# Stick-breaking attention on one core: TensorE runs the triangular passes of a prompt step ahead of the scores of the step two further on

## The chip, the core and the metric

The kernel runs on one core of a Trainium2 chip. The metric is the device time of one execution in microseconds (us), taken as the median of three runs. The engines are TensorE (PE, with its weight loads as PEld), VectorE (DVE), ScalarE (ACT), GpSimd (POOL) and SyncE (SP, which issues most of the transfers).

## What is computed

One inference step of a decoder of two layers, for 1024 prompt tokens and for 8 samples of 4 new tokens each. The change lies in the stick-breaking attention of the second layer (12 heads of 128):

```
z = einsum('bqhd,bkhd->bhqk', q, k) * HEAD_DIM ** -0.5 + bias
mask = kpos < qpos
log_beta = log_sigmoid(z)
log_rem = where(mask, log_beta - z, 0)
later = cumsum(log_rem, reverse=True) - log_rem      # over the keys behind this one
a = where(mask, exp(log_beta + later), 0)
out = einsum('bhqk,bkhd->bqhd', a, v)
```

The prompt group attends to itself. The samples attend to 2048 cached keys and values each, which lie in pages of 128 and are fetched by a page table.

## The kernel before, in words

`stick_phase` runs both groups in one stage. The prompt's part is cut into 144 **steps**. A step is one head, one half of the queries (chunk 0 or 1) and one block of 128 keys, from the last block to the first. A head has 12 steps: four for chunk 0, with n = 128, 256, 384 and 512 query columns, and eight for chunk 1, with n = 128, 256, 384, 512, 512, 512, 512 and 512. Where the block lies on the diagonal (the first four steps of either chunk) a small matmul adds the mask.

For step t the engines do the following. The letters after the line numbers are the names that the texts use.

- TensorE, `scores(t)`: k by q into `zbank[t % 2]` (L2125, two matmul records, since the operands are 4-byte floats), on the diagonal also the mask (L2130). It is called two steps ahead, in `step(t - 2)`.
- ScalarE, `evacuate(t)` (L1868, L1870): absolute value into `soft`, z itself into `z`; `log_part(t)` (L1876, L1878): exp, then ln, in `soft`.
- VectorE, `softplus(t)` (L1962): `spl`. ScalarE, `high(t)` (L1896): its rounded part `spl_hi`. VectorE, `low(t)` (L1971): the rest, `spl_lo`.
- TensorE, the triangular passes: `before_r` by `spl_hi` and `spl_lo` of step t-1 (L2152, L2154), then `suffix_r` by `spl_hi` (L2159) and by `spl_lo` (L2162) of step t, all into the one bank `cbank`, which holds the running sum over a chunk. The first step of a chunk has only the last two. The last pass raises the semaphore `tri`.
- VectorE, `exponent(t)` (L1980): z less `cbank` into `a`, which raises `tsub`. ScalarE (L1885): exp of `a`, which raises `ax`.
- TensorE, `values(t)` (L2141): v by `a` into `obank`, called in `step(t + 1)`, raises `pvd`. At the end of a chunk VectorE multiplies `obank` by the gate (`output`, L1991).

Each engine works through its own list in the order of `order`. Beside two steps (k = 0 to 63) stand the two halves of a unit of cached keys: VectorE turns 4 pages (L2012, two turns in each step), TensorE multiplies them (`unit`, L2178) and sorts the rows (`turned`, L2198); ScalarE copies the rows out (L1902). From k = 7 on, TensorE multiplies one page of values after each step (`page`, L2220), up to the last step but two. Every four units (k = 4, 8, ... on VectorE and ScalarE) the samples' own softplus passes through (L2055, L2059, L1906, L1908, L2067), and two units later their sums (L2205, L2207 on TensorE).

What the lists mean for a step: on VectorE, `step(t)` is the output of the step before if a chunk ended, a turn, `exponent(t)`, `softplus(t + 1)`, a turn, `low(t + 1)`. On ScalarE it is `log_part(t + 1)`, exp of `a`, `high(t + 1)`, `evacuate(t + 2)`:

```
                def step(t):
                    if t + 1 < NSTEP:
                        log_part(t + 1)
                    n = steps[t][4]
                    act.wait_ge(s["tsub"], t + 1)
                    act.activation(a[:, t % 3, 0:n], a[:, t % 3, 0:n], ACT.Exp).then_inc(s["ax"], 1)
                    if t + 1 < NSTEP:
                        high(t + 1)
                    if t + 2 < NSTEP:
                        evacuate(t + 2)
```

Of the kernel before, what the change touches and what calls it, by code (L numbers as in the profile page):

```python
# [1646 lines left out]
def stick_phase(nc, c, A, O, S, begun):  # L1647
# [21 lines left out]
    NSTEP = len(steps)  # L1669
# [30 lines left out]
    with ExitStack() as ctx:  # L1700
# [49 lines left out]
        with nc.Block() as block:  # L1750
# [367 lines left out]
            def _(pe):  # L2118
                def scores(t):
                    h, ch, kb, q0, n, diag, first, last = steps[t]  # L2120
                    if t >= 2:
                        pe.wait_ge(s["zev"], t - 1)
                    if first and ch == 0:
                        pe.wait_ge(hl[h % 2] if h else begun.scored, 32 * ((h + 1) // 2) if h else 32)
                    ins = pe.matmul(zbank[t % 2][:, 0:n], kh[:, h % 2, kb * P:(kb + 1) * P], qh[:, h % 2, q0:q0 + n],  # L2125
                                    start=True, stop=not diag, skip_group_check=True)
                    if diag:
                        if t == 0:
                            pe.wait_ge(s["tris"], 2)
                        ins = pe.matmul(zbank[t % 2][:, 0:P], ident_r[:, :], neg_r[:, :], start=False, stop=True,  # L2130
                                        skip_group_check=True)
                    ins.then_inc(s["zr"], 1)

                def values(t):
                    h, ch, kb, q0, n, diag, first, last = steps[t]
                    pe.wait_ge(s["ax"], t + 1)
                    if first and 2 * h + ch:
                        pe.wait_ge(s["oev"], 2 * h + ch)
                    if first and ch == 0:
                        pe.wait_ge(wl[h % 2] if h else begun.rest, 16 * ((h + 1) // 2) if h else 32)  # L2140
                    pe.matmul(obank[:, 512 - n:512], vh[:, h % 2, kb, :], a[:, t % 3, 0:n], start=first, stop=last,  # L2141
                              skip_group_check=True).then_inc(s["pvd"], 1)

                def step(t):
                    if t + 2 < NSTEP:
                        scores(t + 2)
                    if t:
                        pe.wait_ge(s["tsub"], t)
                    n, first, last = steps[t][4], steps[t][6], steps[t][7]
                    if t and not steps[t - 1][7]:  # L2150
                        m = steps[t - 1][4]
                        pe.matmul(cbank[:, 512 - m:512], before_r[:, :], spl_hi[:, (t - 1) % 3, 0:m], start=False,  # L2152
                                  stop=False, skip_group_check=True)
                        pe.matmul(cbank[:, 512 - m:512], before_r[:, :], spl_lo[:, (t - 1) % 3, 0:m], start=False,  # L2154
                                  stop=False, skip_group_check=True)
                    if t == 0:
                        pe.wait_ge(s["tris"], 4)
                    pe.wait_ge(s["sph"], t + 1)
                    pe.matmul(cbank[:, 512 - n:512], suffix_r[:, :], spl_hi[:, t % 3, 0:n], start=first, stop=False,  # L2159
                              skip_group_check=True)  # L2160
                    pe.wait_ge(s["spo"], t + 1)
                    pe.matmul(cbank[:, 512 - n:512], suffix_r[:, :], spl_lo[:, t % 3, 0:n], start=False, stop=False,  # L2162
                              skip_group_check=True).then_inc(s["tri"], 1)
                    if t:
                        values(t - 1)

# [87 lines left out]
                for e in order:  # L2254
                    if e[0] == "P":
                        step(e[1])
                    if e[0] == "K":
                        unit(e[1], e[2])
                    if e[0] == "T":
                        turned(e[1])  # L2260
                    if e[0] == "C":
                        sums(e[1])
                    if e[0] == "V":
                        page(e[1])
                    if e[0] == "S":
                        select(e[1])
                    if e[0] == "N":
                        new_tokens(e[1])
                    if e == ("P", NSTEP - 1):
                        values(NSTEP - 1)  # L2270
# [91 lines left out]
```

## Time and profile before

| | us |
|---|---|
| median of 3 runs | 2620.87 |
| lowest and highest | 2616.82, 2622.04 |
| the profiled execution | 2618.68 |
| span of its trace | 2617.0 |
| PE busy in the span | 2410.6 (92%) |
| DVE busy | 986.7 (38%) |
| ACT busy | 856.3 (33%) |

The span runs from the first to the last instruction of the trace; the profiled execution lasted 1.68 us longer. The granted clock of TensorE was 0.956 of full speed on average. Shares of the whole span say little here, since the stage that is changed takes about a quarter of it, from about 1734 to 2396 us.

### The profile page before, as it was taken

The numbers are of one execution on the slowest core, as the hardware profiler recorded it, in microseconds if no ns is written. First come the engines' busy times: TensorE is split into PE (matmuls) and PEld (weight loads), VectorE is DVE, ScalarE is ACT, GpSimd is POOL, SyncE is SP. The second block draws the span as 40 slices with busy tenths as digits, with TensorE's granted clock in tenths as the row PEclk, the third lists the DMA queues.
The fourth block names the chain that finished last, engine by engine and source line by source line (L and its number), as shares of the span: only waits on it lengthen the run. The fifth ranks groups of instructions, "written<-read, shape, count | busy, mean of one in ns | idle before, by whom it ended". The sixth has DMA issues, their size and how long they took to land. (4 is left out here: it accounts for less than half of the span.)

```text
span 2617.0 us, 42694 instructions
## 1 busy us (share of the span) xinstructions
PE 2410.6 (92%) x17253; PEld 2001.8 (76%) x17253; DVE 986.7 (38%) x1491; ACT 856.3 (33%) x1684; POOL 191.3 (7%) x377
## 2 busy tenths in 40 slices
PE   4689999998799779999999989879999999997999
PEld 4689999897588679999999989755555555554787
DVE  5421434204511131121112110467777777765211
ACT  4321121114300131111111001347676666766100
POOL 0000000111000000000001111121112111110000
PEclk7889999998899879999999999889999999999999
DMA  5332201204433332233323120758999999985431
GB/s 177 123 99 84 70 16 51 91 25 157 158 97 97 107 105 99 99 106 129 110 98 108 43 87 25 223 185 283 369 387 383 390 385 384 402 297 185 133 93 57
DMA packets 204062, 426.36 MB, mean 163 GB/s; under 512 B 23317, under 2 KB 116609, under 8 KB 203849
## 3 DMA queue, kind: packets, MB, share of 16 engines
q1 hardware_dynamic: 193561, 387.58, 42.1%
q0 software_dynamic: 10304, 36.05, 3.7%
q8 instruction: 136, 2.23, 0.4%
q14 instruction: 61, 0.50, 0.1%
HBM read 361.75 MB, written 62.37 MB: 162 GB/s over the span
## 5 line engine op out<-in xcount | busy, mean ns | idle before, releaser
L2012 DVE STREAM_TRANSPOSE ar_arena<-ar_arena 128x768 f32<-128x768 f32 x172 | 166.1, 967 | 0.0
L1470 ACT ACTIVATE i_stage<-i_bank 128x352 f32<-128x352 f32 x108 | 50.1, 465 | 348.1 <-PE i_bank L82 348.1
L2178 PEld LDWEIGHTS b_krow<-ar_arena,b_qd 128*32 128x32 f32 x3072 | 104.5, 111 | 69.4 <-issue 65.7
L80 PE MATMUL i_bank<-h_hT_hi,h_w_hi 128*128 128x352 f32 x432 | 141.0, 326 | 2.3 <-PEq L75 2.3
L80 PE MATMUL i_bank<-h_hT_hi,i_w_hi 128*128 128x352 f32 x432 | 141.1, 327 | 0.0
L2125 PE MATMUL b_zbank<-bf_qh,bf_kh 128*128 128x512 f32 (+3 forms) x288 | 132.8, 544 | 8.5 <-PEq L75 8.5
L82 PE MATMUL i_bank<-h_hT_hi,i_w_lo 128*128 128x352 f32 x432 | 140.2, 324 | 0.0
L82 PE MATMUL i_bank<-h_hT_hi,h_w_lo 128*128 128x352 f32 x432 | 139.8, 324 | 0.0
L2178 PE MATMUL b_krow<-ar_arena,b_qd 128*32 128x128 f32 x3072 | 139.6, 278 | 0.0
L81 PE MATMUL i_bank<-h_hT_lo,h_w_hi 128*128 128x352 f32 x432 | 139.5, 323 | 0.0
L81 PE MATMUL i_bank<-h_hT_lo,i_w_hi 128*128 128x352 f32 x432 | 139.3, 322 | 0.0
L1885 ACT ACTIVATE b_a<-b_a 128x512 f32<-128x512 f32 (+2 forms) x144 | 75.1, 522 | 170.0 <-DVE b_a L1980 170.0
L2125 PEld LDWEIGHTS b_zbank<-bf_qh,bf_kh 128*128 128x128 f32 x288 | 43.8, 191 | 110.9 <-issue 87.7
L80 PE MATMUL o_bank<-o_w_hi,ar_y_hi 128*128 128x512 f32 x280 | 112.5, 402 | 7.5 <-DVE o_w_lo L1340 7.5
L2141 PE MATMUL b_obank<-b_a,b_vh 128*128 128x512 f32 (+3 forms) x288 | 118.5, 493 | 0.6 <-ACT b_a L1885 0.6
L81 PE MATMUL o_bank<-o_w_lo,ar_y_hi 128*128 128x512 f32 x280 | 112.3, 401 | 0.0
L82 PE MATMUL o_bank<-o_w_hi,ar_y_lo 128*128 128x512 f32 x280 | 112.2, 401 | 0.0
L1980 DVE TENSOR_TENSOR b_a<-b_z,b_cbank 128x512 f32<-128x512 f32 (+2 forms) x144 | 76.8, 533 | 49.0 <-PE b_cbank L2162 48.7
L80 PE MATMUL p_bank<-h_hT_hi,h_w_hi 128*128 128x352 f32 x288 | 94.3, 328 | 0.0
L80 PE MATMUL p_bank<-h_hT_hi,p_w_hi 128*128 128x352 f32 x288 | 93.7, 325 | 0.0
L82 PE MATMUL p_bank<-h_hT_hi,h_w_lo 128*128 128x352 f32 x288 | 93.4, 324 | 0.0
L81 PE MATMUL p_bank<-h_hT_lo,h_w_hi 128*128 128x352 f32 x288 | 93.4, 324 | 0.0
(336 smaller groups left out, 5973.2 us busy)
## 6 DMA issues: line engine op xcount, KB each, us to landing
ar_arena<-in_cache_sb_k_dram SPq DMA_DIRECT2D x172, 384.0 KB
bf_vpage<-in_cache_sb_v_dram SPq DMA_DIRECT2D x78, 768.0 KB, 7.5
b_vpage<-in_cache_sb_v_dram SPq DMA_DIRECT2D x50, 768.0 KB, 7.8
l_w<-in_cache_sb_k_dram SPq DMA_DIRECT2D x84, 384.0 KB, 5.8
ar_arena<-scratch_yT SPq DMA_DIRECT2D x16, 1024.0 KB, 6.6
l_w<-in_w_in_sb_dram SPq DMA_DIRECT2D x8, 1536.0 KB
i_w<-in_w_in_sb_dram SPq DMA_DIRECT2D x8, 1536.0 KB
l_w<-in_w_out_dram SPq DMA_DIRECT2D x20, 512.0 KB, 7.1
```

Of the source, the lines that this page charges most:

```text
L80: pe.matmul(out, stat_hi, mov_hi, start=first, stop=False)
L81: pe.matmul(out, stat_hi, mov_lo, start=False, stop=False)
L82: return pe.matmul(out, stat_lo, mov_hi, start=False, stop=last)
L1470: act.activation(stage[:, b % 2, unit(n)], bank[(b % 2) * 3 + n][:, 0:TT], ACT.Silu if kind == "gate" else ACT.Copy).then_inc(s["evac"], 1)
L1885: act.activation(a[:, t % 3, 0:n], a[:, t % 3, 0:n], ACT.Exp).then_inc(s["ax"], 1)
L1980: dve.tensor_tensor(a[:, t % 3, 0:n], z[:, t % 3, 0:n], cbank[:, lo:512], ALU.subtract).then_inc(s["tsub"], 1)
L2012: dve.transpose(kt[u % 2][:, :, :, x * Q:(x + 1) * Q].rearrange("p h f j -> p (h f) j"), kraw[u % NK][:, x, :].rearrange("p (f j) -> p f j ...
L2125: ins = pe.matmul(zbank[t % 2][:, 0:n], kh[:, h % 2, kb * P:(kb + 1) * P], qh[:, h % 2, q0:q0 + n], start=True, stop=not diag, skip_group_ ...
L2141: pe.matmul(obank[:, 512 - n:512], vh[:, h % 2, kb, :], a[:, t % 3, 0:n], start=first, stop=last, skip_group_check=True).then_inc(s["pvd"], 1)
L2178: ins = pe.matmul(krow[pair * CT:(pair + 1) * CT, 0:P], qd[:, i % 2, at:at + CT], kt[u % 2][:, h, f, :], start=odd == 0 and f == 0, stop=o ...
```

## The change

In TensorE's part of `stick_phase` the call of `scores(t + 2)` moves from the head of `step(t)` to a place behind the four triangular passes and ahead of `values(t - 1)`. Nothing is added or taken away.

```diff
                 def step(t):
-                    if t + 2 < NSTEP:
-                        scores(t + 2)
                     if t:
                         pe.wait_ge(s["tsub"], t)
...
                     pe.wait_ge(s["spo"], t + 1)
                     pe.matmul(cbank[:, 512 - n:512], suffix_r[:, :], spl_lo[:, t % 3, 0:n], start=False, stop=False,
                               skip_group_check=True).then_inc(s["tri"], 1)
+                    if t + 2 < NSTEP:
+                        scores(t + 2)
                     if t:
                         values(t - 1)
```

The lines of TensorE's `step` below the place of the removed call stand two lines higher after the change (L2162 becomes L2160). VectorE, ScalarE, GpSimd and SyncE keep their instructions in the same order.

On TensorE, step 41 (the second of a chunk), from the page of values ahead of it to the values of step 40. Before:

```order
L2220 MATMUL b_vout<-bf_vpage,b_daw 32x512 x3
L2125 MATMUL b_zbank<-bf_qh,bf_kh 128x512
L2130 MATMUL b_zbank<-b_neg_r,b_ident_r 128x128
L2152 MATMUL b_cbank<-b_spl_hi,b_before_r 128x128
L2154 MATMUL b_cbank<-b_spl_lo,b_before_r 128x128
L2159 MATMUL b_cbank<-b_spl_hi,b_suffix_r 128x256
L2162 MATMUL b_cbank<-b_spl_lo,b_suffix_r 128x256
L2141 MATMUL b_obank<-b_a,b_vh 128x128
```

The same place of the changed kernel:

```order
L2220 MATMUL b_vout<-bf_vpage,b_daw 32x512 x3
L2150 MATMUL b_cbank<-b_spl_hi,b_before_r 128x128
L2152 MATMUL b_cbank<-b_spl_lo,b_before_r 128x128
L2157 MATMUL b_cbank<-b_spl_hi,b_suffix_r 128x256
L2160 MATMUL b_cbank<-b_spl_lo,b_suffix_r 128x256
L2125 MATMUL b_zbank<-bf_qh,bf_kh 128x512
L2130 MATMUL b_zbank<-b_neg_r,b_ident_r 128x128
L2141 MATMUL b_obank<-b_a,b_vh 128x128
```

The scores of step 43 (L2125, L2130) stood between the page and the passes; now they stand between the passes and the values.

On TensorE, step 43 (n = 512) and what follows it up to the next page. Before:

```order
L2125 MATMUL b_zbank<-bf_qh,bf_kh 128x512
L2152 MATMUL b_cbank<-b_spl_hi,b_before_r 128x384
L2154 MATMUL b_cbank<-b_spl_lo,b_before_r 128x384
L2159 MATMUL b_cbank<-b_spl_hi,b_suffix_r 128x512
L2162 MATMUL b_cbank<-b_spl_lo,b_suffix_r 128x512
L2141 MATMUL b_obank<-b_a,b_vh 128x384
L2178 MATMUL b_krow<-ar_arena,b_qd 32x128 x12
L2220 MATMUL b_vout<-b_vpage,b_daw 32x512 x3
```

Now:

```order
L2150 MATMUL b_cbank<-b_spl_hi,b_before_r 128x384
L2152 MATMUL b_cbank<-b_spl_lo,b_before_r 128x384
L2157 MATMUL b_cbank<-b_spl_hi,b_suffix_r 128x512
L2160 MATMUL b_cbank<-b_spl_lo,b_suffix_r 128x512
L2125 MATMUL b_zbank<-bf_qh,bf_kh 128x512
L2141 MATMUL b_obank<-b_a,b_vh 128x384
L2178 MATMUL b_krow<-ar_arena,b_qd 32x128 x12
L2220 MATMUL b_vout<-b_vpage,b_daw 32x512 x3
```

What TensorE still has to do once the last pass of step 43 is through is longer by the scores of step 45.

## Rows read from the trace of the kernel before

**Rows 1.** Busy time by stretch (us; x instructions), granted clock, DMA share, GB/s.

```profile
core 0: us, PE busy (x) PEld busy (x) DVE busy (x) ACT busy (x) POOL busy (x), PEclk, DMA share, GB/s
1796.00:2330.00 534.00, 523.16 (x6364) 303.54 (x6363) 408.48 (x657) 366.07 (x814) 87.18 (x210) 1.00 0.99 378
2330.00:2395.00 65.00, 60.26 (x299) 26.44 (x297) 35.76 (x61) 52.74 (x106) 3.60 (x9) 1.00 0.55 196
```

**Rows 2.** Groups by shape, 1738 to 2395: busy us, mean ns, idle us before.

```profile
L2162 PE MATMUL b_cbank<-b_spl_lo,b_suffix_r 128*128 128x512 f32 x72 | 30.7, 427 | 4.9 <-DVE b_spl_lo L1971 4.9
L2159 PE MATMUL b_cbank<-b_spl_hi,b_suffix_r 128*128 128x512 f32 x72 | 30.4, 422 | 7.6 <-ACT b_spl_hi L1896 7.6
L2162 PE MATMUL b_cbank<-b_spl_lo,b_suffix_r 128*128 128x384 f32 x24 | 9.7, 403 | 3.4 <-DVE b_spl_lo L1971 3.0
L2159 PE MATMUL b_cbank<-b_spl_hi,b_suffix_r 128*128 128x384 f32 x24 | 9.0, 377 | 3.9 <-ACT b_spl_hi L1896 3.8
```

**Rows 3.** In order of time, steps 40 and 41: start, length (us), instruction.

```profile
1925.04 1.07 PE L2141 MATMUL b_obank<-b_a,b_vh 128*128 128x512 f32 x2
...
1926.15 0.69 DVE L1991 TENSOR_TENSOR b_gh<-b_obank,b_gh 128x512 f32<-128x512 f32 x1 [2.59 <-PE b_obank L2141]
...
1927.65 0.25 DVE L1980 TENSOR_TENSOR b_a<-b_z,b_cbank 128x128 f32<-128x128 f32 x1
...
1928.19 1.13 PE L2125 MATMUL b_zbank<-bf_qh,bf_kh 128*128 128x512 f32 x2
...
1929.05 0.38 DVE L1971 TENSOR_TENSOR b_spl_lo<-b_spl,b_spl_hi 128x256 fp32r<-128x256 f32 x1
...
1929.21 0.28 PE L2152 MATMUL b_cbank<-b_spl_hi,b_before_r 128*128 128x128 f32 x1
...
1929.61 0.28 PE L2162 MATMUL b_cbank<-b_spl_lo,b_suffix_r 128*128 128x256 f32 x1
```

**Rows 4.** The same view, steps 42 and 43.

```profile
1936.38 0.52 DVE L1980 TENSOR_TENSOR b_a<-b_z,b_cbank 128x384 f32<-128x384 f32 x1
...
1938.07 0.67 ACT L1868 ACTIVATE b_soft<-b_zbank,c_rowb 128x512 f32<-128x512 f32 x1
1938.22 0.50 PE L2159 MATMUL b_cbank<-b_spl_hi,b_suffix_r 128*128 128x512 f32 x1 [0.21 <-ACT b_spl_hi L1896]
...
1939.02 0.50 PE L2162 MATMUL b_cbank<-b_spl_lo,b_suffix_r 128*128 128x512 f32 x1 [0.30 <-DVE b_spl_lo L1971]
```

**Rows 5.** The same view, TensorE: waits and prices at steps 2, 27, 123 and 135.

```profile
1748.74 0.44 PE L2159 MATMUL b_cbank<-b_spl_hi,b_suffix_r 128*128 128x384 f32 x1 [1.59 <-ACT b_spl_hi L1896]
...
1863.61 0.70 PE L2125 MATMUL b_zbank<-bf_qh,bf_kh 128*128 128x256 f32 x2
...
1864.21 0.39 PE L2152 MATMUL b_cbank<-b_spl_hi,b_before_r 128*128 128x384 f32 x1
...
2312.20 0.50 PE L2162 MATMUL b_cbank<-b_spl_lo,b_suffix_r 128*128 128x512 f32 x1 [0.30 <-DVE b_spl_lo L1971]
...
2362.58 0.50 PE L2159 MATMUL b_cbank<-b_spl_hi,b_suffix_r 128*128 128x512 f32 x1 [1.18 <-ACT b_spl_hi L1896]
```

**Rows 6.** The same view, TensorE, steps 141 and 142.

```profile
2384.05 1.12 PE L2125 MATMUL b_zbank<-bf_qh,bf_kh 128*128 128x512 f32 x2
...
2385.24 0.39 PE L2154 MATMUL b_cbank<-b_spl_lo,b_before_r 128*128 128x512 f32 x1
2385.47 0.40 PE L2159 MATMUL b_cbank<-b_spl_hi,b_suffix_r 128*128 128x512 f32 x1
...
2387.88 0.50 PE L2152 MATMUL b_cbank<-b_spl_hi,b_before_r 128*128 128x512 f32 x1
2388.22 0.39 PE L2154 MATMUL b_cbank<-b_spl_lo,b_before_r 128*128 128x512 f32 x1
```

**Rows 7.** Busy time by stretch, at the start of the stage.

```profile
1743.00:1749.50 6.50, 4.60 (x46) 3.13 (x43) 5.49 (x11) 4.95 (x11) 2.71 (x9) 0.98 0.97 332
1749.50:1754.00 4.50, 4.48 (x64) 3.61 (x65) 3.98 (x7) 3.72 (x10) 0.00 (x0) 0.62 1.03 378
```

## The prediction

> **What bounds the kernel now.** I read the busy time by stretch first. From 1796 to 2330 us, where cached keys and prompt steps run side by side, PE is busy for 523.16 of 534 us at the full clock, DVE for 408.48 and ACT for 366.07; in the last steps PE is busy for 60.26 of 65 us and ACT for 52.74 [rows 1]. The DMA share there is 0.99, yet no group of PE waits for a transfer, so data come in time. PE sets the pace, and what can be won or lost is its idle time, since the change leaves its work alone.
>
> The groups by shape say where that idle time is: ahead of the two passes that read the split softplus, 7.6 and 3.9 us ahead of L2159 and 4.9 and 3.4 us ahead of L2162, 19.8 us together in the whole stage [rows 2]. Those are waits for ACT's `spl_hi` and DVE's `spl_lo`. So there are places where a chain over DVE and ACT sets the pace. The question is what that chain starts from.
>
> The order of time answers it. In step 40, the first of a chunk, DVE stood idle for 2.59 us and started the output at 1926.15; it waits for the values of step 39 (L2141, from 1925.04), which TensorE runs after the passes of step 40 and, in both versions, after scores(42). Only then come a turn and `exponent(40)` at 1927.65, and `low(41)` from 1929.05 to 1929.43 [rows 3]. I call this chain V. It starts from `values`, not from `tri`. TensorE got to L2162 of step 41 at 1929.61, 0.18 later than needed [rows 3]. The chain falls further behind there, because the samples' softplus passes through DVE and ACT at that place, and at step 43 TensorE waits for it: 0.21 and 0.30 us ahead of the last two passes [rows 4].
>
> **The change, part by part.**
>
> *What moves.* Relative to the start of a step, the passes come earlier by the scores of step t+2, and the values stay where they are. Prices, start to start: scores with 512 columns and mask 1928.19 to 1929.21, 1.02 us [rows 3]; 256 columns and mask 1863.61 to 1864.21, 0.60 us [rows 5]; 512 columns without mask: from 2384.05 to the start of L2154 at 2385.24 less one pass of 0.23 (2385.47 less 2385.24), 0.96 us [rows 6]. For 128 and 384 columns with mask I take 0.38 and 0.81, by the same slope.
>
> *Where TensorE sets the pace (most steps).* Nothing: the same instructions in another order, and `tri` earlier, which DVE and ACT can't turn into anything as long as TensorE is the one that is waited for. Step to step, a pass now has scores(t+1) ahead of it since the last `tri`, where it had scores(t+2); both are mostly 512 wide.
>
> *In the second steps of chunks.* Chain V ends when it did, but TensorE arrives at L2162 1.02 us earlier. Where it arrived 0.18 us late it now waits some 0.84 us [rows 3]. In every other chunk the trace has about 1.8 us in place of 0.18, so nothing shows there.
>
> *In the steps after it.* `low(42)`, `low(43)` hang on chain V too, DVE and ACT being busy or waiting for each other, so `tri(43)` comes when it did. `scores(44)` in the new place would be done 0.96 us after `tri(42)`, far ahead of ACT's evacuation at 1938.07 [rows 4], so ACT gets no new wait.
>
> *At the hand-back.* This is the term that decides. When the chain lets TensorE go, at `tri(43)`, the kernel before had already run scores(45) under the wait; the changed one has not, and does so while it is the bound. So each hand-back costs the scores of the step two further on. It is won back only where the chain starts from a `tri`, which comes earlier by about as much.
>
> *Count.* The waits of steps 26 and 27 repeat every 24 steps up to step 123, five times (last: 2312.20) [rows 5]; each hands back ahead of the scores of a 256-column step: 5 x 0.60 = 3.0. The wait at step 43 stands at steps 19, 43, 67, 91 and 115; it hands back ahead of 512 columns: 5 x 0.96 = 4.8 [rows 4, 6]. Ahead of that, in the first 16 steps, hand-backs after steps 2 (a wait of 1.59 us [rows 5]), 6 and 15: 0.38 + 0.96 + 0.60 = 1.9, and 0.3 for two whose chain starts from `tri`. At the end, after step 135 (1.18 us of wait [rows 5]) 0.6, after 131 and 142 0.2 each: 1.0. The steps 11 and 3 of some heads have less than 0.3 us of slack today, and the scores that go in ahead of their passes shrink from 0.60 to less: six times some 0.15, 0.9. Sum: 3.0 + 4.8 + 1.9 + 0.3 + 1.0 + 0.9 = 11.9 us. Every wait that DVE or ACT loses in exchange lies on an engine that isn't the bound.
>
> *Neighbours.* After a page or a key unit, whose weights fill 32 columns, the first full-width matmul was L2125 and is now L2152. The first L2152 after a page takes 0.34 us (2387.88 to 2388.22) where one in a row of passes takes 0.23 [rows 6]: 0.11 more. L2125 stands behind a page in nearly all steps before, so its own part can't be told apart: if its 0.96 us hold the same 0.11, the move is free; if none, it costs 0.11 x 142 = 15.6 us. A lower end under nothing is excluded, since no load becomes shorter than the one that is now hidden behind L2162. I take 2 us, near the free end: the two records of L2125 take 0.96 where four passes of 512 columns would take 4 x 0.23 = 0.92 with four gaps between instructions instead of two, so part of a load is held in them. The Trainium skill, page "TensorE: Matmul & The Clock Gate", section "The mechanism", says that a weight load overlaps running matmuls only where their row groups differ, and its section "LDWEIGHTS" prices a load by its columns alone, 107 ns for 128; by that either first matmul pays the same, an estimate of nothing for the move instead of up to 15.6 us.
>
> *Sum.* 2618.68 + 11.9 + 2 = 2632.6 for the profiled execution. The median was 2.2 us above it, and single executions spread by more than that; I say 2633.
>
> **The rivals.**
>
> *No change (about 2621).* The hand-backs cost nothing if, in the later steps, TensorE finds slack of its own, that is, if the chain's end rather than TensorE keeps setting the pace after step 43. Against it: PE is busy for 98% of that stretch [rows 1] and waits only at those steps. For it: my terms are small (0.6 to 1 us each), and a tenth of a us of slack in DVE or ACT at twenty places eats several of them.
>
> *Faster (about 2600).* The passes are what ACT and DVE wait for; if the chain at the waiting steps starts from `tri` after all, it ends up to 1.02 us earlier and the waits ahead of L2159 and L2162 shrink. All of them are 19.8 us [rows 2]: 2620.87 less 19.8 = 2601. It decides from the point where the output of a chunk isn't the last to hold `exponent` back. Against it stands the 2.59 us of idle DVE ahead of L1991 [rows 3], which the change doesn't touch. For steps without an output it may hold in part.
>
> *Slower by more: the weight load (about 2647).* Every step pays the 0.11 us [rows 6]: 2633 less the 2 already counted, plus 15.6.
>
> *Slower by more: the clock (about 2650).* From 1743 to 1749.5 PE was busy for 4.60 of 6.5 us, and in the 4.5 us after it was granted 0.62, at times the lower level of 1.2 GHz instead of 2.4 [rows 7]. That loses 0.38 x 4.5 = 1.7 us. If each of the ten longer waits of the middle did this, 17 us would be added. Against it: the granted clock is 1.00 over the whole middle, today's waits included [rows 1], and they grow by 1 us or less each. The Trainium skill, same page, section "What's actually happening", has the clock drop after idleness; by that rule the same 17 us would follow, should the waits be long enough.
>
> **How the numbers follow.** The forecast 0.62, no change 0.18, faster 0.10, weight load 0.06, clock 0.04. 0.2% is 5.2 us, about what a measurement of this kernel can tell from no change. The forecast's own range is 2625 to 2638: half of the early and late terms either way, and a few us of the weight load. With its lower edge and the two dear cases, slower by over 0.2% is 0.70; no change with a little of the forecast is 0.20; faster 0.10. The range leaves out the faster case and the far ends: 2619 to 2642.
>
> **What would show each step.** In the changed trace: (1) the idle time ahead of the last two passes in the stage rises from 19.8 us to about 32 us, while PE's busy time is unchanged; (2) at step 41 and its like, L2160 waits for `spl_lo` by 0.8 us, where L2162 didn't wait; (3) the time from the start of the values of step 39 to the last pass of step 43 is within 0.3 us of today's 1939.02 - 1925.04 = 13.98; (4) from there to the same point in the next head it grows by about 1 us; (5) ACT has no new wait for `zbank`; (6) L2150 behind a page takes 0.34 us and L2125 behind L2160 less than 0.96; (7) the clock stays at 1.00 in the middle. I am wrong if the idle time ahead of the passes falls, which would mean that the chain starts from `tri`, or if the span grows while it stays, which points to the weight loads.

## The result: slower by 0.35%

The changed kernel takes 2632.02 us (median of 5 runs, 2623.99 to 2635.46), the kernel before 2620.87 us (2616.82 to 2623.95, 5 runs). The ratio is 1.0035, with a 95% interval of 1.0019 to 1.005. The forecast was 2633 us, with 0.70 on slower.

The profiled execution of the changed kernel is the one of 2632.02 us (span 2630.3); that of before took 2618.68 (span 2617.0). In all that follows, a step's end is taken as the start of the first TensorE instruction behind its passes. From the end of step 0 to that of step 143 the stage takes 654.43 us before and 667.68 after: 13.25 us more, which is all but 0.1 of the 13.34 between the two executions. Outside the stage nothing moved.

**The profile after.** First the busy time by stretch: all of the middle, then the two places at which the granted clock fell, each with the stretch ahead of it.

```profile
core 0: us, PE busy (x) PEld busy (x) DVE busy (x) ACT busy (x) POOL busy (x), PEclk, DMA share, GB/s
1810.00:2368.00 558.00, 544.60 (x6416) 310.34 (x6410) 414.64 (x668) 379.85 (x840) 88.39 (x215) 1.00 0.97 368
...
1788.00:1794.50 6.50, 5.04 (x69) 2.89 (x68) 4.99 (x8) 5.37 (x13) 2.99 (x8) 1.00 0.95 343
1794.50:1798.90 4.40, 4.40 (x32) 2.49 (x31) 2.33 (x5) 1.69 (x5) 0.00 (x0) 0.61 0.32 85
...
2368.00:2374.60 6.60, 4.76 (x22) 2.22 (x20) 3.09 (x6) 5.88 (x11) 0.00 (x0) 1.00 1.01 416
2374.60:2378.80 4.20, 4.20 (x15) 1.37 (x14) 3.02 (x5) 3.65 (x10) 0.00 (x0) 0.59 0.84 346
```

PE still sets the pace: 544.60 of 558 us at the full clock. Behind the waits near 1794 (step 11) and 2374 (step 135) TensorE ran for part of some 4 us at its lower level of 1.2 GHz. A mean of 0.61 over 4.40 us and of 0.59 over 4.20 loses 0.39 x 4.40 = 1.7 and 0.41 x 4.20 = 1.7 us. The kernel before had a fall at 1749.5 [rows 7] and another near 1774, and none at these two places. What the clock took from the stage is read from short stretches around each fall; the first of them holds the end of the lower clock with which the stage begins. Steps 0 to 28, before (with [rows 7] for the second fall):

```profile
1739.50:1870.13 130.63, 121.61 (x1464) 75.05 (x1463) 104.04 (x197) 86.94 (x195) 23.56 (x54) 0.96 0.85 298
...
1739.50:1744.50 5.00, 4.60 (x55) 3.44 (x54) 5.00 (x19) 1.67 (x4) 4.47 (x9) 0.63 0.99 253
...
1773.50:1778.00 4.50, 4.50 (x32) 2.71 (x31) 3.55 (x5) 2.01 (x4) 0.00 (x0) 0.62 0.27 91
```

The changed kernel, steps 0 to 28 (the fall at 1794.5 is shown above):

```profile
1739.39:1874.73 135.34, 124.63 (x1464) 76.88 (x1464) 104.32 (x197) 87.25 (x196) 23.67 (x54) 0.95 0.82 285
...
1739.39:1744.50 5.11, 5.11 (x56) 4.03 (x57) 5.11 (x19) 1.78 (x5) 4.58 (x9) 0.57 0.87 215
...
1750.00:1754.50 4.50, 4.50 (x66) 3.87 (x65) 3.98 (x12) 3.22 (x9) 0.00 (x0) 0.62 1.02 380
...
1774.00:1778.50 4.50, 4.50 (x12) 2.69 (x11) 3.76 (x6) 1.68 (x4) 0.00 (x0) 0.62 0.28 104
```

Before lost 0.37 x 5.00 + 2 x 0.38 x 4.50 = 5.3 us to the clock in the first part; the changed kernel lost 0.43 x 5.11 + 2 x 0.38 x 4.50 + 1.7 = 7.3 there and 1.7 at the end. Of the 13.25 us more, then, about 3.7 are clock and 9.5 are order. Each loss counts the lower clock as if TensorE never waited in it, so this split is an estimate; a second execution, further on, comes out 1 us from it.

The groups by shape, 1738 to 2405 us, answer to [rows 2] (busy us, mean ns, idle us before):

```profile
L2160 PE MATMUL b_cbank<-b_spl_lo,b_suffix_r 128*128 128x512 f32 x71 | 30.3, 426 | 4.4 <-DVE b_spl_lo L1971 4.3
L2157 PE MATMUL b_cbank<-b_spl_hi,b_suffix_r 128*128 128x512 f32 x71 | 30.0, 423 | 7.3 <-ACT b_spl_hi L1896 7.1
L2160 PE MATMUL b_cbank<-b_spl_lo,b_suffix_r 128*128 128x384 f32 x24 | 9.7, 403 | 1.3 <-DVE b_spl_lo L1971 1.1
...
L2157 PE MATMUL b_cbank<-b_spl_hi,b_suffix_r 128*128 128x384 f32 x24 | 8.6, 356 | 3.4 <-ACT b_spl_hi L1896 3.3
L2157 PE MATMUL b_cbank<-b_spl_hi,b_suffix_r 128*128 128x256 f32 x24 | 8.6, 358 | 1.7 <-ACT b_spl_hi L1896 0.6
L2160 PE MATMUL b_cbank<-b_spl_lo,b_suffix_r 128*128 128x256 f32 x24 | 8.1, 338 | 4.3 <-DVE b_spl_lo L1971 4.2
L2157 PE MATMUL b_cbank<-b_spl_hi,b_suffix_r 128*128 128x128 f32 x24 | 8.1, 336 | 3.9 <-ACT b_spl_hi L1896 3.9
```

The four groups of [rows 2] went from 19.8 us to 4.4 + 7.3 + 1.3 + 3.4 = 16.4; the 256-column L2160, which had no wait, now has 4.3. All groups of the two passes together went from 21.6 to 26.3. The idle column rose by 5 us, far less than the stage. The order of time shows why. These are steps 40 to 44 of the changed kernel, as [rows 3, 4, 6] showed them before (start, length, instruction):

```profile
1930.38 1.07 PE L2141 MATMUL b_obank<-b_a,b_vh 128*128 128x512 f32 x2
...
1931.49 0.69 DVE L1991 TENSOR_TENSOR b_gh<-b_obank,b_gh 128x512 f32<-128x512 f32 x1 [3.13 <-PE b_obank L2141]
...
1933.52 0.33 PE L2150 MATMUL b_cbank<-b_spl_hi,b_before_r 128*128 128x128 f32 x1
...
1934.07 0.38 PE L2157 MATMUL b_cbank<-b_spl_hi,b_suffix_r 128*128 128x256 f32 x1
...
1934.38 0.38 DVE L1971 TENSOR_TENSOR b_spl_lo<-b_spl,b_spl_hi 128x256 fp32r<-128x256 f32 x1
...
1934.82 0.39 PE L2160 MATMUL b_cbank<-b_spl_lo,b_suffix_r 128*128 128x256 f32 x1 [0.36 <-DVE b_spl_lo L1971]
1935.04 1.02 PE L2125 MATMUL b_zbank<-bf_qh,bf_kh 128*128 128x512 f32 x2
...
1935.96 0.43 PE L2141 MATMUL b_obank<-b_a,b_vh 128*128 128x128 f32 x2
...
1943.55 0.49 PE L2157 MATMUL b_cbank<-b_spl_hi,b_suffix_r 128*128 128x512 f32 x1 [0.20 <-ACT b_spl_hi L1896]
1944.35 0.50 PE L2160 MATMUL b_cbank<-b_spl_lo,b_suffix_r 128*128 128x512 f32 x1 [0.30 <-DVE b_spl_lo L1971]
1944.68 1.02 PE L2125 MATMUL b_zbank<-bf_qh,bf_kh 128*128 128x512 f32 x2
1945.54 0.81 PE L2141 MATMUL b_obank<-b_a,b_vh 128*128 128x384 f32 x2
1948.14 0.50 PE L2150 MATMUL b_cbank<-b_spl_hi,b_before_r 128*128 128x512 f32 x1
1948.48 0.39 PE L2152 MATMUL b_cbank<-b_spl_lo,b_before_r 128*128 128x512 f32 x1
```

Three readings. At step 41 the four passes take 1934.82 - 1933.52 = 1.30 us from first to last, where they took 1929.61 - 1929.21 = 0.40 [rows 3]; that is the scores' time, turned into waiting. The profile calls only 0.36 of it idle, because a pass that waits has a longer record than one that streams (L2160 0.39 us here, L2162 0.28 before). From the start of the values of step 39 to the last pass of step 43 it is 1944.35 - 1930.38 = 13.97 us, before 13.98: chain V did not shorten. And behind that pass TensorE now runs the scores of step 45, 1945.54 - 1944.68 = 0.86 us, which before it had behind it.

The last passes of the steps that hand back, further on (steps 51, 67 and 123): first before, then after.

```profile
1978.06 0.50 PE L2162 MATMUL b_cbank<-b_spl_lo,b_suffix_r 128*128 128x512 f32 x1 [0.31 <-DVE b_spl_lo L1971]
...
2050.99 0.51 PE L2162 MATMUL b_cbank<-b_spl_lo,b_suffix_r 128*128 128x512 f32 x1 [0.29 <-DVE b_spl_lo L1971]
```

```profile
1984.27 0.50 PE L2160 MATMUL b_cbank<-b_spl_lo,b_suffix_r 128*128 128x512 f32 x1 [0.30 <-DVE b_spl_lo L1971]
...
2057.94 0.50 PE L2160 MATMUL b_cbank<-b_spl_lo,b_suffix_r 128*128 128x512 f32 x1 [0.30 <-DVE b_spl_lo L1971]
...
2322.97 0.50 PE L2160 MATMUL b_cbank<-b_spl_lo,b_suffix_r 128*128 128x512 f32 x1 [0.30 <-DVE b_spl_lo L1971]
```

From step 43 to 51 it was 1978.06 - 1939.02 [rows 4] = 39.04 us and is 1984.27 - 1944.35 = 39.92, 0.88 more. From 51 to 67, 72.93 became 73.67, 0.74 more. From 43 to 123 it was 2312.20 [rows 5] - 1939.02 = 373.18 and is 378.62, 5.44 more. So the loss comes evenly, a pair of hand-backs at a time.

### The profile page after: what moved, and what is told of

The parts are those of the page before. It is cut to its first block and busy times, and to the rows that moved or that the text cites. A ratio compares the mean times of both kernels' runs of the same rounds, so it can differ in the third digit from the quotient of the medians.

```text
span 2630.3 us, 42694 instructions
## 1 busy us (share of the span) xinstructions
PE 2419.0 (92%) x17253; PEld 2006.0 (76%) x17253; DVE 988.2 (38%) x1491; ACT 857.0 (33%) x1684; POOL 191.4 (7%) x377
## 5 line engine op out<-in xcount | busy, mean ns | idle before, releaser
L2125 PE MATMUL b_zbank<-bf_qh,bf_kh 128*128 128x512 f32 (+3 forms) x288 | 120.1, 499 | 8.5 <-PEq L75 8.5
L82 PE MATMUL p_bank<-h_hT_hi,p_w_lo 128*128 128x352 f32 x288 | 93.4, 324 | 0.0
L81 PE MATMUL p_bank<-h_hT_lo,p_w_hi 128*128 128x352 f32 x288 | 92.9, 322 | 0.0
```

The lines of the kernel that those rows point to most:

```text
L81: pe.matmul(out, stat_hi, mov_lo, start=False, stop=False)
L82: return pe.matmul(out, stat_lo, mov_hi, start=False, stop=last)
```

## The experiments

Their interest is in the middle of the stage: from the end of step 28 to that of step 124, 446.04 us before and 451.99 after, at a granted clock of 1.00 in all but one kernel. It holds eight hand-backs. The table gives it for all kernels, with the parts ahead of it and behind it. "Lost" is what the granted clock took from that part, (1 - clock) x length, read from short stretches around each fall as above. It came to 9.0 and 3.4 us in two executions of the changed kernel, so differences in the outer parts are taken net of it.

| kernel | steps 0 to 28 (lost) | 28 to 124 (lost) | 124 to 143 (lost) | ratio to before, 95% |
|---|---|---|---|---|
| before | 130.63 (5.3) | 446.04 | 77.76 | 1 |
| changed | 135.34 (7.3) | 451.99 | 80.35 (1.7) | 1.0035, 1.0019 to 1.005 |
| changed, second profile | 132.25 (3.4) | 451.93 | 78.93 | 1.004, 1.0028 to 1.0052 |
| values before scores | 132.29 (6.7) | 443.25 | 77.36 | 0.9997, 0.9988 to 1.0006 |
| ten steps changed | 132.37 (5.4) | 456.55 (5.1) | 77.77 | 1.0053, 1.004 to 1.0065 |
| all but those ten | 134.00 (6.9) | 446.99 | 78.94 | 1.0014, 1.0005 to 1.0022 |
| values first at a turnover | 129.81 (7.4) | 437.77 | 76.28 | 0.9954, 0.994 to 0.9968 |
| output late | 125.13 (3.4) | 435.35 | 77.85 (1.7) | 0.9939, 0.9925 to 0.9952 |
| output late, changed order | 133.11 (8.3) | 436.43 | 77.42 (1.7) | 0.9946, 0.9933 to 0.996 |
| output and samples late | 123.83 (3.4) | 432.47 | 77.27 | 0.9926, 0.9912 to 0.9939 |

The theory: chain V, from values through the output, sets when the passes of the waiting steps can run, and each hand-back costs the scores that no longer stand ahead of it. The rivals were those of the prediction, and one that came with the result: that ACT, with its scores later, is starved for `zbank`.

**Only the ten steps.** `scores(t + 2)` moves behind the passes at the ten steps of the middle that hand back, and nowhere else. Theory: the whole loss, from 10 steps of 144.

```diff
+                    late = t % 24 in (3, 19) and 16 < t < 128
-                    if t + 2 < NSTEP:
+                    if t + 2 < NSTEP and not late:
                         scores(t + 2)
...
+                    if t + 2 < NSTEP and late:
+                        scores(t + 2)
                     if t:
                         values(t - 1)
```

> The scores stand behind the passes only in ten steps (19, 27, 43, 51, 67, 75, 91, 99, 115, 123), those at which the chain over VectorE and ScalarE hands the pace back to TensorE; everywhere else as before. Hand-back theory: the ten cost what they cost in the changed kernel, about 0.9 us each for steps 19, 43, ... and 0.6 for 27, 51, ..., 7 to 8 us together, about 2628. Rival (the other order costs a little in every step, weights or neighbours): 10 of 142 steps, under 1 us, about 2621.5.

Measured: 2634.99 us against 2621.33, where I had expected 2628. Ten steps cost as much as the whole change, or more: the intervals of the two ratios overlap. At the six hand-backs without a fall of the clock the next end comes 0.85 to 0.87 us late ahead of 512 columns and 0.54 ahead of 256, and most other steps of the middle are as before to 0.02 us; 5 x 0.86 + 5 x 0.54 is 7.0 us for the ten. The rest is the clock, which this experiment was not meant to touch: it fell behind four of the ten waits, those of steps 27, 43, 75 and 91, where the next end comes 2.16, 2.50, 2.00 and 2.40 us late; less the hand-back that is 1.62, 1.64, 1.46 and 1.54, together 6.3 us. Step 43, by stretch and in order of time:

```profile
1932.00:1944.30 12.30, 10.90 (x150) 5.97 (x139) 10.72 (x19) 9.36 (x20) 2.92 (x8) 1.00 1.03 406
1944.30:1949.00 4.70, 4.70 (x35) 2.12 (x33) 3.48 (x6) 3.82 (x8) 0.58 (x1) 0.64 1.01 406
```

```profile
1943.09 0.49 PE L2160 MATMUL b_cbank<-b_spl_hi,b_suffix_r 128*128 128x512 f32 x1 [0.64 <-ACT b_spl_hi L1896]
1943.89 0.50 PE L2163 MATMUL b_cbank<-b_spl_lo,b_suffix_r 128*128 128x512 f32 x1 [0.31 <-DVE b_spl_lo L1971]
1944.23 1.61 PE L2125 MATMUL b_zbank<-bf_qh,bf_kh 128*128 128x512 f32 x2
1945.64 1.48 PE L2141 MATMUL b_obank<-b_a,b_vh 128*128 128x384 f32 x2
```

The scores take 1945.64 - 1944.23 = 1.41 us here against 0.86 in the changed kernel. There the wait is spread over steps 41 and 43; here steps 41 and 42 run their scores ahead as before, and all of it stands ahead of one step's passes (0.64 us ahead of L2160 against 0.20). So it matters too how a wait is spread.

**All but those ten.** The same condition, inverted:

```diff
+                    late = not (t % 24 in (3, 19) and 16 < t < 128)
```

> The counterpart: the scores stand behind the passes in every step but those ten. Hand-back theory: the 7 to 8 us of the middle are gone; what stays is what the start and the end of the stage cost, 4 to 6 us with the two falls of the clock, about 2625; in the trace the time from step 28 to step 124 is within 1 us of that of the kernel before. Rival (a small cost in every step): 132 of 142 steps keep it, about 2631.

Measured: 2624.38 us against 2621.33, and 0.95 us in the middle. With 132 of 142 calls of `scores` in the new order the middle has lost nearly nothing, so there the change costs only at hand-backs. This ends the weight load as a rival: 93% of the calls have the new neighbours. The changed kernel itself says the same: from the first instruction behind the scores and values of one step to that of the next, 74 of the 96 steps of the middle take what they took before, to 0.03 us. What is left of the 0.14% (3.7 us) is at the start and the end, where the hand-backs of steps 2, 6, 15 and 135 are still in the new order: net of the clock 134.00 - 6.9 = 127.1 against 130.63 - 5.3 = 125.3, so 1.8 us, and 1.2 at the end.

**The changed kernel again,** for a second profile:

> The changed kernel once more, for a second profile and more times: 2628 to 2634. If the two falls of the granted clock (after the passes of step 11 and of step 135) follow from the longer waits ahead of them, they stand at the same steps; if they are chance, elsewhere or absent. The shift of the middle (step 28 to step 124 about 6 us longer than before) is the same in either case.

Measured: 2630.77 us (2626.95 to 2637.47), a ratio of 1.004 (1.0028 to 1.0052). The middle is 5.89 us longer than before's where the first profile had 5.95. At steps 11 and 135 the clock did not fall this time, nor near step 6; the two stretches that lost are the last two rows:

```profile
1795.10:1799.50 4.40, 4.40 (x37) 2.50 (x35) 2.34 (x5) 2.52 (x7) 0.00 (x0) 1.00 0.33 91
...
2373.50:2377.00 3.50, 3.50 (x17) 1.63 (x17) 2.81 (x5) 2.98 (x9) 0.00 (x0) 1.00 0.96 395
...
1741.45:1745.50 4.05, 4.05 (x50) 3.01 (x51) 4.05 (x16) 0.87 (x4) 3.70 (x6) 0.58 1.05 256
1751.00:1755.50 4.50, 4.16 (x63) 3.14 (x62) 4.02 (x8) 4.04 (x11) 0.00 (x0) 0.62 0.98 352
```

The stage is 663.11 us long, 8.7 more than before, with 0.42 x 4.05 + 0.38 x 4.50 = 3.4 us lost to the clock against 5.3: net of it 10.6 us more, where the first profile had 9.5. So the cost of the order is the same in both executions to about 1 us over the stage, and to 0.1 us in the middle, where the clock was full; the falls come and go around it.

**Values before scores.** The passes stay early, but the values come right behind them, ahead of the scores. If chain V starts from the values, this gives it back what the scores behind a hand-back cost. The edit is shown against the changed kernel.

```diff
                               skip_group_check=True).then_inc(s["tri"], 1)
-                    if t + 2 < NSTEP:
-                        scores(t + 2)
                     if t:
                         values(t - 1)
+                    if t + 2 < NSTEP:
+                        scores(t + 2)
```

> The changed kernel with values(t-1) ahead of scores(t+2), so both tri and the values come early. Hand-back theory: chain V starts 0.76 us earlier (scores of 384 columns with mask) and each hand-back costs 0.96 or 0.6, so the middle comes out within 1 us of the kernel before; the whole at 2621 to 2625. Rival (the order itself costs): still about 2631. Second rival: the scores are now so late (about 1.8 us behind tri) that ScalarE's evacuation waits for them; then ScalarE shows waits for zbank and the time is above 2632.

Measured: 2621.08 us, no change against before. The middle is 443.25 us, 2.8 below before, where I had expected it within 1: read from behind the scores and values of one step to the same place of the next, 52 of its 96 steps are 0.04 to 0.08 us shorter, which I had not counted and which no run here took apart. So the passes ahead of the scores are no loss as such; only with the values behind the scores are they. In the whole stage ACT was starved for `zbank` just once, for 1.0 us, although its scores came later than in any other kernel:

```profile
1776.74 0.69 ACT L1868 ACTIVATE b_soft<-b_zbank,c_rowb 128x512 f32<-128x512 f32 x1 [1.03 <-PE b_zbank L2125]
```

In the changed kernel no wait of ACT ended with `zbank`. That rival falls.

**Values first at a turnover.** The order of before, but in the first step of a chunk the values of the last chunk's end go ahead of scores and passes, so that chain V starts about 1 us earlier.

```diff
+                    turn_over = t > 0 and steps[t - 1][7]
+                    if turn_over:
+                        values(t - 1)
                     if t + 2 < NSTEP:
                         scores(t + 2)
...
-                    if t:
+                    if t and not turn_over:
                         values(t - 1)
```

> The kernel before, but in the first step of each chunk (23 steps) the values of the step before run ahead of everything else, ahead of the scores too; scores stay early. Hand-back theory: chain V starts about 1 us earlier (scores of 384 columns with mask 0.8 and two short passes 0.2), the waits at the last two passes of the steps after it shrink by up to 1 us at each of some 13 places, and nothing is handed back later: 2607 to 2613, faster than both. Rival (the chain starts from tri, not from the values): no change, 2621.

Measured: 2608.62 us against 2621.53, as expected; the middle is 8.27 us shorter. Values of step 39, scores behind them, and the output:

```profile
1920.53 1.13 PE L2141 MATMUL b_obank<-b_a,b_vh 128*128 128x512 f32 x2
...
1921.69 0.69 DVE L1991 TENSOR_TENSOR b_gh<-b_obank,b_gh 128x512 f32<-128x512 f32 x1 [1.61 <-PE b_obank L2141]
```

DVE's wait for the values is 1.61 us in place of 2.59 [rows 3] and of 3.13 in the changed kernel. Moving the start of the chain moves the stage, which is what the theory says and what a chain from `tri` would not do.

**The output taken off the chain.** If DVE, first in its queue, holds `exponent` and `low` back by waiting for the values, then the output can simply come last in the step.

```diff
                 def step(t):
                     u, x = t // 2 + 1, t % 2 * 2
-                    if t and steps[t - 1][7]:
-                        output(t - 1)
...
                     if t + 1 < NSTEP:
                         low(t + 1)
+                    if t and steps[t - 1][7]:
+                        output(t - 1)
```

> The kernel before, but VectorE does the output of a chunk at the end of its step, behind low(t+1), so exponent, softplus and low no longer stand behind the values. Hand-back theory: chain V is gone, and most of the 20 us of waits ahead of the passes with it, except where ScalarE's sample softplus holds VectorE up: 2606 to 2614. Rival (the output is not what holds the chain): 2621. If the values of the next step now wait for the output, it is slower, above 2623.

Measured: 2605.4 us against 2621.53, just below the range that I gave. DVE at step 40:

```profile
1919.06 0.29 DVE L1980 TENSOR_TENSOR b_a<-b_z,b_cbank 128x128 f32<-128x128 f32 x1 [0.80 <-PE b_cbank L2162]
...
1920.80 0.68 DVE L1991 TENSOR_TENSOR b_gh<-b_obank,b_gh 128x512 f32<-128x512 f32 x1
```

`exponent(40)` now follows its own pass, and the output waits for nothing. Chain V is gone.

**The same with the order of the changed kernel.** This is the sharpest test: the change is made, but the chain that it was said to hurt is not there.

> The same move of the output in the changed kernel. Hand-back theory: the change costs because the chain starts from the values and not from tri; without the output in the chain it costs nothing, so this is within 4 us of the run with the output late in the old order. Rival (the order itself costs in every step): 11 us above that run.

Measured: 2608.15 us. The middle is 436.43 us, against 435.35 in the order of before: the change costs 1.08 us there, where with chain V it cost 5.95. What is left goes with waits that TensorE still has there, six of at most 0.3 us in this kernel; that they belong to the samples' chain is argued, not shown. In the first 28 steps the order still costs 133.11 - 8.3 = 124.8 against 125.13 - 3.4 = 121.7, some 3.1 us net of the clock, about what it costs there with chain V. That I can't explain by chain V; the work of the first steps has other waits, which no run here took apart. That the same move costs 5.95 us in the middle or 1.08, depending on where DVE does one multiplication per chunk, shows the mechanism for the middle.

**The samples off the chain too.** Beside its waits for TensorE's passes, what DVE waits for longest in "output late" is ACT's part of the samples' softplus:

```profile
1927.50 0.56 DVE L2067 SCALAR_TENSOR_TENSOR b_dsp<-b_dz,b_dx 128x384 f32<-128x384 f32 x1 [1.54 <-ACT b_dx L1908]
```

So DVE's half of it is held back to the end of the prompt step that follows in the order of work. The output stays late as in the run above; the edit shows only what is new.

```diff
+                held = []
                 for e in order:
                     if e[0] == "P":
                         step(e[1])
+                        if held:
+                            sample_softplus(held.pop())
...
                     if e[0] == "E":
-                        sample_softplus(e[1])
+                        held.append(e[1])
```

> The output late on VectorE, the scores early as before, and VectorE's part of the samples' softplus (L2067) one step later too, so that VectorE doesn't stand still for ScalarE in steps 26, 42, ... Hand-back theory: what is left of the waits in the middle (steps 26, 27, 42, 43 and their like) goes, another 0.5 to 1 us at ten places beyond the kernel with the output late (2605.4): 2597 to 2602, faster than all others. Rival (those waits come from ScalarE's own load there): no better than 2604 to 2607. If the samples' sums on TensorE (L2205) now wait for GpSimd, it is slower than 2606.

Measured: 2599.52 us (2597.0 to 2603.61) against 2619.48, a ratio of 0.9926 (0.9912 to 0.9939). The same addition, and PE in the stage's middle:

```profile
1929.11 0.55 DVE L2067 SCALAR_TENSOR_TENSOR b_dsp<-b_dz,b_dx 128x384 f32<-128x384 f32 x1
```

```profile
1796.00:2322.00 526.00, 524.53 (x6407) 307.61 (x6406) 417.45 (x662) 372.68 (x826) 81.12 (x210) 1.00 1.00 387
```

PE is idle for 1.5 us of 526, where it was for 10.8 of 534 [rows 1]. This version beats both kernels, and the order that the change touches has at most those 1.5 us left to win in the middle: what TensorE waited for there was DVE's order, not its own.

## Why the prediction came out, and where it missed

*The mechanism held.* Chain V starts from the values (13.97 us to the last pass of step 43, before 13.98), the scores' time turns into a wait at steps 41 to 43, and what was run under the wait is owed at the hand-back. The experiment with ten steps has that cost and falls of the clock, the one with all the other steps changed hardly has it, and the one without chain V loses four fifths of it in the middle. For the first 28 steps the account is not shown: the change costs some 3 us there with chain V and without it. The "faster" rival falls with the unchanged 13.97, and "no change" with the 0.86 us at each hand-back: TensorE found no slack of its own after it.

*The price of a hand-back was too high.* I took 0.96 and 0.60 us; measured are 0.86 and 0.54, so eight in the middle cost 4 x 0.86 + 4 x 0.54 = 5.6 us, not 6.2. The 0.96 held the full-width weight load behind a page, 0.11 us. In the new place the scores stand behind a pass and the load is hidden: 1945.54 - 1944.68 = 0.86, while L2150 behind a page takes 1948.48 - 1948.14 = 0.34. So the neighbours' move is free here, and my 2 us for it were 2 too many. The Trainium skill, page "TensorE: Matmul & The Clock Gate", section "LDWEIGHTS", prices a load by its columns, 107 ns for 128; the trace agrees in what shows between matmuls, with 0.10 less on L2125 and 0.11 more on the first pass, while the records of such loads last 0.19 us. By that rule alone I should have taken both numbers. The prediction's other rule, on row groups, is not what the trace shows: full-width loads share all rows, and yet a pass right behind another takes 0.23 us and one behind a page 0.34 [rows 6], so the load between two passes is hidden.

*The small terms.* For steps 11 and 3 of some heads I had six times 0.15, 0.9 us. Steps 63 and 111 show 0.21 each and those of the kind of step 11 nothing. Up to step 28 the sum had 1.9 + 0.3 for the early hand-backs and 0.96 + 0.60 for steps 19 and 27, 3.8 in all. Net of the clock it is 128.0 - 125.3 = 2.7 us in the first profile and 128.8 - 125.3 = 3.5 in the second; steps 19 and 27 take 1.4 of that, so the early ones cost about 1.3 to 2.1. At the end I said 1.0, and measured are 80.35 - 1.7 - 77.76 = 0.9 and 1.2.

*The clock was left out of the sum.* I gave it a chance of 0.04 as ten falls in the middle, and there was none. But outside the middle it took 3.7 us more than before from the profiled execution, at places that I had priced without. That the total came so near to the forecast is partly luck: the terms added up to 13.9 us, the order costs 9.5 to 10.6, and the clock of that execution filled the rest. The ratios of the two sets of runs, 1.0035 and 1.004, are 9.2 and 10.5 us, near the cost of the order and well short of 13.9.

*The signs that I named.* (1) failed: the idle time ahead of the last two passes rose by 5 us, not by 12, and PE's busy time in the whole profile went up, though the instructions are the same. At step 41 0.90 us of waiting appear as 0.36 us of idle time. The wait has to be read from start to start. PE's busy time also holds what a lower clock stretches. (2) is right read in that way (0.90 us where I said 0.84), wrong by the row's own figure. (3), (5), (6) and (7) came as said. (4) came in the main, with 0.88 us to step 51 and 0.74 from there to step 67: 1.6 us over two heads, 0.8 for each.

## What to carry to other kernels

When an engine in the lead waits for a chain over other engines, whatever it runs ahead of that wait is free, and whatever is moved behind it is paid in full at the moment the chain lets go; so find the instruction from which the chain starts before moving anything: here an earlier start of the chain won 0.46%, and earlier passes won nothing. Where the head of a queue waits for something that nobody else needs soon (here DVE's output of a chunk, then half of a softplus), moving that to the back of its step was worth more here, 0.61% and then 0.74%, than any order tried on the busy engine. A total that agrees with its forecast is checked term by term: here several terms that were too high and one that was left out made up for each other.

## What the runs showed of the hardware

The granted clock fell here after waits of 1.4 to 1.8 us in sum, and at one place it fell in one execution of a kernel and not in the next. In the changed kernel PE was busy for 5.04 of 6.5 us at step 11, and the clock was 0.61 in the next 4.4 us; in the second profile the same place had 1.00. In the kernel with ten steps changed, waits of 1.4 us in sum (10.90 busy of 12.30 us) were followed by 0.64, and so at four of ten such places, while the changed kernel, with that waiting spread over steps 41 to 43 and their like, had no fall at any of the ten in two executions. Each of these falls costs 1.5 to 1.7 us, which is more than the 0.54 to 0.86 us of work that a hand-back owes. The Trainium skill, page "TensorE: Matmul & The Clock Gate", section "What's actually happening", has only two levels, 1.2 and 2.4 GHz; the scores' 1.41 us against 0.86 fit a stretch that lies for the most part at the lower. What decides at one place between a fall and none stayed open. For timing it means that the same stage of one kernel took 667.68 and 663.11 us in two executions, and that a difference of that size between two profiles is read net of the granted clock or not at all.
